# A hybrid encoder layer on eight cores: in-place inputs of the first forward tile, another backward order, one pool of PSUM banks, another tail

## The chip, the cores and the metric

The kernel runs on one Trainium2 chip, on all 8 cores at once; each core computes one element of the batch and shares nothing with the others. Each core has five engines with programs of their own: TensorE (PE, matmuls into eight PSUM banks of 128x512 float32), VectorE (DVE), ScalarE (ACT), GpSimd (POOL, here for memory sets and for DMAs of the software queue) and SyncE (SP, here for DMAs of the hardware queue alone). The metric is the device time in microseconds of the slowest core.

## The reference, cut to what matters

```python
# per core: x (4096, 1024) float32, mem (256, 1024), one layer
n = rms_norm(x)
q_r, fz_f, fz_b, i_r, g_r, q_a, k_a, v_a, gate_r, gate_a = split(n @ w_in)
o = scan_forward(silu(q_r), fz_f, i_r) + scan_backward(silu(q_r), fz_b, i_r)
y_rec = (rms_norm(o) * silu(g_r)) @ w_br_rec        # 4 heads of 128, gated linear recurrence
y_att = window_attention(rotary(q_a), rotary(k_a), v_a, |i-j| <= 128, sink) @ w_br_att
h = x + (sigmoid(gate_r) * y_rec + sigmoid(gate_a) * y_att) @ w_out
h = h + memory_attention(rms_norm(h), rms_norm(mem))
u, g = split(rms_norm(h) @ w_up)                    # 2 x 2816 columns
h = h + (silu(conv3(g)) * u) @ w_down               # conv over neighbouring positions
out = rms_norm(h)
```

## The kernel before, in words

The sequence is cut into NT = 8 tiles of T = 512 positions; the features lie on the partitions (8 groups of 128, KC = 8). Five functions write one program for each engine (`pe_program` from L393, `act_program`, `dve_program`, `pool_program`, `sp_program`), and all walk the same list `order`, made by hand in `stage_order` (L180 to L235). An engine runs its part of each stage in the order of that list, so an instruction that waits holds everything behind it on its engine. Engines meet only through semaphores.

**Backward half.** Eight tiles, from the end of the sequence to its start. Of each tile the input x is normed (`n1S`: squares on ACT, L742; `n1M`: a matmul with ones on PE, L431, then Ln and Exp on ACT, L750 and L752; `n1N`: the multiplications on DVE, L984), projected with weights that stay in SBUF (`qr`, `fz`, `ir`, `kv`; L421, L461, L475), and the backward scan of the tile before it (`sc(i-1, 0..4)`: masked scores L1097, states L1112 and L1115 on DVE, their bfloat16 copies L834 on ACT) is laid between its projections. `e1`, `e1s`, `e2`, `e3` prepare the decays (L784, L1035, L1074, L1082), `an` the rotary angles, `mk` projects one eighth of the memory's keys and values. The normed inputs lie in turn in `nA` and `nF`. The normed input, silu(q), v, the attention's k and v, the angles and the backward outputs go to DRAM scratch (ntscr, sqscr, vscr, kscr, vvscr, rotscr, obscr) and come back in the forward half.

**Forward half.** Eight tiles in the sequence's order. Of a tile: `fz` (reads the normed input back from `nA`), attention (`q`, `at`), the forward scan (`sc`, DVE L1090 adds the backward outputs from `BQ`), `gr`, `og1`, `og2`, eight merge stages `m`, `wo`, norm, memory attention (`mq`, `mh`, `mo`). The 22 up stages of the tile before (`up`: two projections of 8 matmuls into two banks, then convolution, gate and product on ACT and DVE; the product L1236 frees the first bank) and the 8 down stages of the tile before that (`dn`) are laid between them, then `fin`, the final norm. After the last tile come its 22 ups, its 8 downs, its final norm, and `ep`: the last position's column, which the convolution delays by one, is computed by streaming the 11 pieces of the down weights once more for matmuls with one column each (`down` L686 to L693, DVE L1274).

**PSUM.** `take` (L399) deals banks from two rings of four, each in turn: ring Y for the scans of the backward half and for up, down and the final norm of the forward half, ring X for all else. A bank dealt is waited for until its last reader is done, whichever of the four comes next.

**Queues.** SP's queue carries the weight pieces of the forward half (two rings in `WR`, A of 4 slots, B of 3, 512 KB each, L1496, issued when a slot is freed), the loads of x in the backward half and all stores to scratch. POOL's queue carries at the start the five direct weight loads that cast float32 to bfloat16 (L1311, issued at once), the 33 casts of the other weights into `wscr` in DRAM (L1317), the loads from scratch (L1358 to L1381, L1419, L1427), the loads of x in the forward half and the stores of the output. The first forward tile's normed input, v, silu(q) and k/v are loaded at the end of the backward half (`mk(7)`, L1343 to L1350), its backward outputs in `kT(8)` (L1413).

Of the kernel before, what the change touches and what calls it, by code (L numbers as in the profile page):

```python
# [5 lines left out]
F32 = mybir.dt.float32  # L6
# [175 lines left out]
def stage_order(NT):  # L182
# [4 lines left out]
    for i in range(NT):  # L187
        y = [("sc", i - 1, p) for p in range(5)] if i else []
        for name in ("qr", "kT", "sc", "fz", "e1", "sc", "ir", "nk", "e1s", "kv", "sc", "e2", "n1S", "an", "sc", "e3", "n1M", "sc", "mk"):
# [4 lines left out]
            elif name == "nk":  # L194
                order += [("nkS", 0), ("nkM", 0)] if i == 0 else []
            elif name in ("n1S", "n1M", "an"):
# [27 lines left out]
    order += [("uf", NT - 1)] + down(NT - 1)  # L224
    order += [("finS", NT - 1), ("ep", 0), ("finM", NT - 1), ("epS", 0), ("epM", 0)]
# [9 lines left out]
def build_program(SEQ):  # L235
# [94 lines left out]
    nbuf = lambda idx: nA if idx % 2 == 0 else nF  # L330
# [24 lines left out]
    def squares_home(kind, k):  # L355
        if kind in ("n1", "nk"):
            return MGb[:, 4 + k, :] if k < 4 else XF[:, 14 + k, :]
        return LFb[:, k, 0:T]
# [34 lines left out]
    def pe_program():  # L393
        pe = Lane(nc.tensor)
        PE = nc.tensor
        at = {"pos": 0, "X": 0, "Y": 0}
# [27 lines left out]
        def norm_M(kind, t):  # L424
            q = nq(kind, t)
            N = MEM if kind == "nk" else 1 if kind == "ep" else T
            ps = take("Y" if kind in ("fin", "ep") else "X", ("ms", q), S("rs"), 2 * q + 1)
# [5 lines left out]
        def fz(u):  # L433
            if u < 8:
                pe.wait_ge(S("w_fzb"), 16)
            else:
                pe.wait_ge(S("nld"), 16 * (u - 7))
            for hd in range(4):
# [40 lines left out]
        def mk(i):  # L479
            pe.wait_ge(S("mkl"), 16 * (i + 1))  # L480
            pe.wait_ge(S("nrm"), 8 * nq("nk", 0) + 8)
            ps = take("X", ("mk", i), S("mkc"), i + 1)
# [10 lines left out]
        def kT(u):  # L493
# [3 lines left out]
            for half in range(2):  # L497
                ps = take("X", ("kT", u, half), S("ktok"), 2 * u + half + 1)
# [7 lines left out]
        def scan_out(u, p):  # L506
            pi, qt, v = pair_of(u, p), scan_home(u), vt_home(u)
            o_done = (S("obc"), 4 * u + p + 1) if u < 8 else (S("osum"), 4 * (u - 8) + p + 1)
            pso = take("Y" if u < 8 else "X", ("o", u, p), *o_done)
# [14 lines left out]
        def sc(u, p):  # L524
# [4 lines left out]
            ring = "Y" if u < 8 else "X"  # L529
            pi, kq, v = pair_of(u, p), scan_home(u), vt_home(u)  # L530
            psA = take(ring, ("A", u, p), S("atm"), 4 * u + p + 1)
# [10 lines left out]
            for ci in (2 * p, 2 * p + 1):  # L542
                n = 8 * u + ci
                p0 = 64 * (chunk_of(u, ci) % 2)
                psU = take(ring, ("Up", n), S("U"), n + 1)
# [5 lines left out]
        def q(ti, half):  # L551
            for j in (2 * half, 2 * half + 1):
                r = 8 + 4 * ti + j
                w = weights("A", f"q{j}", S("qa"), 2 * r + 2)
                for i in range(2):
                    ps = take("X", ("r", r, i), S("rt"), 2 * r + i + 1)
# [1038 lines left out]
```

## Time and profile before

| | us |
|---|---|
| profiled execution, device time | 3198.98 |
| its span, slowest core (7) | 3197.4 |
| spans of the eight cores | 3162.3 to 3197.4 |
| median of 3 runs (lowest, highest) | 3202.66 (3185.78, 3213.31) |
| mean granted TensorE clock, all cores | 0.900 to 0.908 |

The rows below are of the slowest core in the profiled execution, in microseconds from the span's start. A timeline row gives start, duration, engine, line, operation, output and inputs, shapes, the number of instructions merged into it, and in brackets the idle time before it with what ended it. A waits row gives the waiting engine and line, what it waited for, the total, the number of waits and the longest. The granted clock is 1.0 at 2.4 GHz and 0.5 at 1.2 GHz.

### The profile page before, as it was taken

To read this page: it belongs to the slowest core of one execution; us is meant where nothing else is said; L and a number is where in the kernel's file an instruction comes from. 1 tells how busy PE (TensorE), PEld (TensorE's weight loads), DVE (VectorE), ACT (ScalarE), POOL (GpSimd) and SP (SyncE) were. 2 spreads that over 40 slices of the span, in tenths; PEclk is the share of its full clock that TensorE was granted. 3 is DMA by queue.
4 is the path that set the end of the run, shared out by engine and by line. 5 is a ranking of instruction groups with operands and counts; after the bars stand their busy time and mean duration, and the time that the engine had idled before them with its cause. 6 is when DMAs were issued, how large, how long until landed. Compare 5 with 4: busy or idle time off the path is not lost.

```text
span 3197.4 us, 42366 instructions; the slowest of 8 cores (3162.3 to 3197.4 us)
## 1 busy us (share of the span) xinstructions
PE 2567.2 (80%) x13252; PEld 1166.5 (36%) x13252; DVE 1742.4 (54%) x3104; ACT 1329.3 (42%) x2307; POOL 72.9 (2%) x136
## 2 busy tenths in 40 slices
PE   3667767368779988998899799979997999789774
PEld 1333334123334443443344334434343444334332
DVE  1665665443555465565556555565555656555451
ACT  2555564333443534444344525352534353434221
POOL 0000000000000000000000000000000000000000
PEclk9877878579789999998999899989998999899997
DMA  7768759894334435543644364427442743363434
GB/s 177 143 142 159 156 123 191 136 141 137 106 104 139 139 118 156 160 139 105 163 140 138 99 177 134 150 85 186 137 138 78 204 139 119 91 179 90 119 107 145
DMA packets 120118, 438.79 MB, mean 137 GB/s; under 512 B 11968, under 2 KB 14304, under 8 KB 113248
## 3 DMA queue, kind: packets, MB, share of 16 engines
q1 hardware_dynamic: 97888, 330.32, 34.9%
q0 software_dynamic: 22016, 105.76, 18.1%
q8 instruction: 116, 1.90, 0.2%
q14 instruction: 98, 0.80, 0.1%
HBM read 430.18 MB, written 82.35 MB: 160 GB/s over the span
## 4 chain that ended last, share of the span: by engine, by line
PE 57%; DVE 15%; DMA 12%; ACT 9%; issue 7%; DVEq 1%; ACTq 0%; SPq 0%; POOL 0%; POOLq 0%
PE ps L421 42%; PE ps L692 9%; DMA sb_WR<-wscr 7%; DVE sb_cF L1233 1%; DVE sb_Vs L1112 1%; DMA sb_par<-par 1%; DVE sb_XF L1236 1%; DVE sb_nA L984 1%; DMA obscr<-sb_cF 1%; ACT ps L910 1%; PE ps L431 1%; DMA sb_oatok<-pos 1%; DVE sb_BQ L1035 1%; ACT L910 1%; DVE sb_cF L1249 1%
## 5 line engine op out<-in xcount | busy, mean ns | idle before, releaser
L421 PE MATMUL ps<-sb_nF,sb_WR 128*128 128x512 bf16 x3136 | 780.0, 404 | 135.4 <-DVE sb_XF L1236 119.4
L421 PE MATMUL ps<-sb_nA,sb_WR 128*128 128x512 bf16 x2880 | 690.5, 395 | 62.9 <-DMA sb_WR<-wscr 38.9
L421 PEld LDWEIGHTS ps<-sb_nF,sb_WR 128*128 128x128 bf16 x3136 | 316.2, 103 | 571.8 <-issue 265.3
L421 PEld LDWEIGHTS ps<-sb_nA,sb_WR 128*128 128x128 bf16 x2880 | 288.3, 101 | 444.9 <-issue 139.7
L421 PE MATMUL ps<-sb_XA,sb_WR 128*128 128x512 bf16 x1536 | 352.3, 383 | 8.8 <-DVE sb_XA L1171 4.0
L692 PE MATMUL ps<-sb_XF,sb_WR 128*128 128x512 bf16 x1408 | 317.5, 382 | 30.4 <-DVE sb_XF L1236 15.7
L1233 DVE SCALAR_TENSOR_TENSOR sb_cF<-ps,sb_cF 128x512 f32<-128x512 f32 x176 | 121.1, 688 | 246.0 <-ACT ps L910 246.0
L421 PEld LDWEIGHTS ps<-sb_XA,sb_WR 128*128 128x128 bf16 x1536 | 151.5, 99 | 196.2 <-issue 21.2
L692 PEld LDWEIGHTS ps<-sb_XF,sb_WR 128*128 128x128 bf16 x1408 | 134.4, 98 | 205.2 <-issue 53.6
L859 ACT ACTIVATE sb_PT<-ps 128x512 bf16<-128x512 f32 x188 | 98.8, 600 | 257.5 <-PE ps L588 257.1
L924 ACT COPY sb_ucar<-ps 128x1 f32<-128x1 f32 x176 | 27.8, 158 | 404.6 <-PE ps L421 401.1
L1181 DVE SCALAR_TENSOR_TENSOR sb_MG<-sb_MG,ps 128x512 f32<-128x512 f32 x128 | 87.2, 687 | 171.1 <-PE ps L421 171.1
L834 ACT CAST sb_S<-sb_Vs 128x512 bf16<-128x512 f32 x126 | 77.6, 616 | 242.8 <-DVE sb_Vs L1112 242.8
L881 ACT ACTIVATE sb_MG<-ps 128x512 f32<-128x512 f32 x128 | 76.3, 597 | 235.7 <-PE ps L421 235.7
L742 ACT ACTIVATE sb_LF<-sb_hT 128x512 bf16<-128x512 f32 (+1 forms) x200 | 111.7, 611 | 107.8 <-DVE sb_hT L1263 40.6
L910 ACT ACTIVATE ps<-sb_cF 128x512 f32<-128x512 f32 x176 | 105.3, 598 | 116.4 <-DVE sb_cF L1251 115.7
L1249 DVE SCALAR_TENSOR_TENSOR sb_cF<-ps,sb_cwh,sb_cF 128x511 f32<-128x511 f32 x176 | 131.9, 750 | 19.6 <-DVE sb_cF L1247 0.9
L1251 DVE SCALAR_TENSOR_TENSOR sb_cF<-ps,sb_cwh,sb_cF 128x510 f32<-128x510 f32 x176 | 131.7, 748 | 18.9
L926 ACT ACTIVATE sb_cF<-ps,sb_cwh 128x512 f32<-128x512 f32 x176 | 139.7, 794 | 0.2
L1263 DVE TENSOR_TENSOR sb_hT<-sb_hT,ps 128x512 f32<-128x512 f32 x64 | 43.9, 686 | 152.0 <-PE ps L692 152.0
L1236 DVE TENSOR_TENSOR sb_XF<-sb_cF,ps 128x511 bf16<-128x511 f32 x176 | 119.7, 680 | 0.2 <-issue 0.2
L1247 DVE TENSOR_TENSOR sb_cF<-sb_cF,sb_bnd 128x2 f32<-128x2 f32 x176 | 27.8, 158 | 160.4 <-ACT sb_cF L926 160.4
(192 smaller groups left out, 2873.7 us busy)
## 6 DMA issues: line engine op xcount, KB each, us to landing
sb_WR<-wscr SPq DMA_DIRECT2D x531, 512.0 KB, 3.8
wscr<-wall POOLq DMA_DIRECT2D x32, 1024.0 KB, 20.6
sb_hT<-x SPq DMA_DIRECT2D x8, 2048.0 KB, 30.3
sb_hT<-x POOLq DMA_DIRECT2D x7, 2048.0 KB, 14.5
out<-sb_hT POOLq DMA_DIRECT2D x6, 2048.0 KB, 20.0
obscr<-sb_cF SPq DMA_DIRECT2D x32, 256.0 KB, 10.9
sb_nA<-ntscr POOLq DMA_DIRECT2D x8, 1024.0 KB, 6.6
sb_BQ<-obscr POOLq DMA_DIRECT2D x8, 1024.0 KB, 6.9
```

Source lines behind the costliest of these rows:

```text
L421: mm = PE.matmul(ps[:, 0:N], w[:, o + k * 128:o + k * 128 + 128], rhs(k), start=(k == 0), stop=(k == nk - 1))
L692: mm = PE.matmul(ps[:, 0:N], dnw["w"][:, f % 16 * 128:f % 16 * 128 + 128], rhs(k), start=(k == 0), stop=(k == JF - 1))
L742: act(squares_home(kind, k)[:, 0:N], src[:, k, c0:c0 + N], AF.Square).then_inc(S("sq"), 1)
L834: copy(S16[:, n % 2], Vs[:, :, :]).then_inc(S("s16"), 1)
L859: act(PT[:, kvh * 3 + s, :], PS[bank_of["sc", a, kvh, s]][:, :], AF.Exp, scale=0.125).then_inc(S("pexp"), 1)
L910: act(PS[bank_of["pg", i]][:, :], cF[:, i % 3, :], AF.Tanh).then_inc(S("gt"), 1)
L926: act(cF[:, i % 3, :], pg[:, :], AF.Identity, scale=cwh[:, 44 + jf:45 + jf], bias=cwh[:, 66 + jf:67 + jf]).then_inc(S("c0"), 1)
L1181: stt(t, t, 1.0, PS[bank_of[y, e]][:, :], ALU.add, ALU.mult).then_inc(S("mg"), 1)
L1233: stt(cc, PS[bank_of["pg", i]][:, :], 1.0, cc, ALU.add, ALU.mult).then_inc(S("si"), 1)
L1236: tt(XF[:, jf, 1:T], cc[:, 1:T], PS[bank_of["pu", i]][:, 0:T - 1], ALU.mult).then_inc(S("fx"), 1)
L1249: stt(cc[:, 1:T], pg[:, 0:T - 1], cwh[:, 22 + jf:23 + jf], cc[:, 1:T], ALU.mult, ALU.add).then_inc(S("cv"), 1)
L1251: stt(cc[:, 2:T], pg[:, 0:T - 2], cwh[:, jf:jf + 1], cc[:, 2:T], ALU.mult, ALU.add).then_inc(S("cv"), 1)
```

## The change

1. The banks are one pool of eight: `take` picks the bank whose last reader stands earliest in the order, and waits for that.
2. In a backward tile the next tile's squares and sums (`n1S`, `n1M`) come before `ir` and its multiplications (`n1N`) between `e1s` and `kv`; they came late in the tile, with `n1N` last, behind `n1M`.
3. POOL's direct weight loads wait until the first tile of x has landed.
4. The last backward tile's normed input lies in `nA` (the two buffers are swapped) and the first forward tile reads it there; its backward outputs stay in `cF` and two rows of `XF`, and DVE adds them from there. The two stores and the two loads are gone.
5. The other loads from scratch move from POOL's queue to SP's, at given stages.
6. `ep` goes ahead of the last tile's downs; each of their matmuls is followed by one with a single column and the same weights into a second bank. The second pass over the down weights is gone.

```diff
-        for name in ("qr", "kT", "sc", "fz", "e1", "sc", "ir", "nk", "e1s", "kv", "sc", "e2", "n1S", "an", "sc", "e3", "n1M", "sc", "mk"):
+        for name in ("qr", "kT", "sc", "fz", "e1", "nk", "n1S", "sc", "n1M", "ir", "e1s", "n1N", "kv", "sc", "e2", "an", "sc", "e3", "sc", "mk"):
...
-    order += [("uf", NT - 1)] + down(NT - 1)
-    order += [("finS", NT - 1), ("ep", 0), ("finM", NT - 1), ("epS", 0), ("epM", 0)]
+    order += [("uf", NT - 1), ("ep", 0)] + down(NT - 1)
+    order += [("finS", NT - 1), ("epS", 0), ("finM", NT - 1), ("epM", 0)]
...
-    nbuf = lambda idx: nA if idx % 2 == 0 else nF
+    nbuf = lambda idx: nF if idx % 2 == 0 else nA
+    ob_home = lambda g: XF[:, 18:20, :].rearrange("p a n -> p (a n)").bitcast(F32) if g == 4 * NT - 1 else cF[:, g % 3, :]
...
-        def take(ring, key, sem, n):
-            b = (4 if ring == "X" else 0) + at[ring] % 4
-            at[ring] += 1
+        def take(key, sem, n, last=None):
+            b = min(range(8), key=lambda i: bank_free.get(i, (-1, 0))[0:2])
             if b in bank_free:
-                pe.wait_ge(*bank_free[b])
-            bank_free[b] = (sem, n)
+                pe.wait_ge(*bank_free[b][2:])
+            at["taken"] += 1
+            bank_free[b] = (at["pos"] if last is None else last, at["taken"], sem, n)
...
+            last = where[("up", ti, jf + 1) if jf + 1 < JF else ("uf", ti)]
+            ps = take(("pu", i), S("fx"), i + 1, last)
...
+            if ti == NT - 1:
+                pe.wait_ge(S("actl"), 4)
+                psl = take(("dl", j), S("h3"), 8 * ti + j + 1)
...
+                if ti == NT - 1:
+                    mm = PE.matmul(psl[:, 0:1], w, actl[:, k:k + 1], start=(k == 0), stop=(k == JF - 1))
...
+                if u == 8:
+                    ve.wait_ge(S("obc"), 4 * NT)
+                    ob = ob_home(4 * NT - p)
+                else:
+                    ve.wait_ge(S("obld"), 16 * (u - 8))
+                    ob = BQ[:, p - 1, :]
+                tt(TH[:, p - 1, :], PS[bank_of["o", u, p - 1]][:, :], ob, ALU.add).then_inc(S("osum"), 1)
...
+        po.wait_ge(S("xl0"), 16)
         direct("qr", 4096, WR[:, 4096:8192])
...
+        def n_load(ti):
+            sp.wait_ge(S("nst0"), 64)
+            sp.wait_ge(S("nst1"), 48)
+            sp.wait_ge(S("va"), 8)
+            sp.wait_ge(S("mq"), 8 * ti)
+            dma(out=nA[:], in_=nts_d[ti]).then_inc(S("nld"), 16)
...
+        def kT(u):
+            if u > 8:
...
+                sp.wait_ge(S("qt"), 4 * u + 4)
+                dma(out=BQ[:], in_=ob_d[4 * ti:4 * ti + 4].rearrange("q p n -> p q n")).then_inc(S("obld"), 16)
...
+        def mk(i):
+            if i + 1 == NT:
+                sp.wait_ge(S("hgo"), 28)
+                v_load(0)
+                sq_load(0)
+                kv_load(0)
```

On SP the other loads stand in `att` at its last step (angles, k and v), in `sc(u, 4)` (v), in the second half of `mq` (normed input) and in the last `mh` (silu(q)).

## Rows read from the trace of the kernel before

**Rows 1.** The page: span, and busy time of each engine.

```profile
span 3197.4 us, 42366 instructions; the slowest of 8 cores (3162.3 to 3197.4 us)
...
PE 2567.2 (80%) x13252; PEld 1166.5 (36%) x13252; DVE 1742.4 (54%) x3104; ACT 1329.3 (42%) x2307; POOL 72.9 (2%) x136
```

**Rows 2.** Waits of the whole run: engine, line waited for: us, times, longest.

```profile
PE ps L421 <- DVE sb_XF L1236: 119.4, 50, 5.1
...
PE ps L596 <- DVE sb_oatok L1150: 62.1, 23, 5.0
```

**Rows 3.** DMA issues of the whole run: count, KB each, median us to landing.

```profile
wscr<-wall POOLq DMA_DIRECT2D x32, 1024.0 KB, 20.6
...
sb_hT<-x POOLq DMA_DIRECT2D x7, 2048.0 KB, 14.5
...
sb_BQ<-obscr POOLq DMA_DIRECT2D x8, 1024.0 KB, 6.9
```

**Rows 4.** Timeline of the start, VectorE: start, duration, instruction, idle before it.

```profile
42.24 0.17 DVE L1283 TENSOR_TENSOR sb_sm<-sb_par 128x8 f32<-128x8 f32 x1 [42.24 <-DMA sb_par<-par]
...
105.48 2.49 DVE L1074 SCALAR_TENSOR_TENSOR sb_XA<-sb_TH,sb_LF 128x512 bf16<-128x512 f32 x4
```

**Rows 5.** Timeline of the start, TensorE.

```profile
52.77 11.66 PE L421 MATMUL ps<-sb_nA,sb_WR 128*128 128x512 bf16 x32 [3.79 <-DVE sb_nA L984]
...
100.28 2.14 PE L431 MATMUL ps<-sb_MG,sb_conb 128*128 128x512 bf16 x4 [11.56 <-ACT sb_MG L742]
```

**Rows 6.** Timeline, the fourth backward tile, VectorE.

```profile
234.08 5.38 DVE L984 SCALAR_TENSOR_TENSOR sb_nF<-sb_hT,sb_par,sb_RS 128x512 bf16<-128x512 f32 x8
...
258.87 0.69 DVE L1097 TENSOR_TENSOR sb_ATm<-ps,sb_con 128x512 bf16<-128x512 f32 x1 [5.48 <-PE ps L535]
...
263.56 0.69 DVE L1112 TENSOR_TENSOR sb_Vs<-sb_U,sb_gam 128x512 f32<-128x512 f32 x1 [2.54 <-ACT sb_S L834]
...
273.38 1.29 DVE L1011 TENSOR_TENSOR sb_PT<-ps,sb_rot 128x512 f32<-128x512 f32 x2
...
290.75 0.69 DVE L1112 TENSOR_TENSOR sb_Vs<-sb_U,sb_gam 128x512 f32<-128x512 f32 x1 [3.00 <-ACT sb_S L834]
```

**Rows 7.** Timeline, the same tile, ScalarE.

```profile
283.42 2.17 ACT L742 ACTIVATE sb_MG<-sb_hT 128x512 bf16<-128x512 f32 x4
```

**Rows 8.** Timeline, end of the seventh backward tile, VectorE.

```profile
478.11 2.49 DVE L1074 SCALAR_TENSOR_TENSOR sb_XA<-sb_TH,sb_LF 128x512 bf16<-128x512 f32 x4
```

**Rows 9.** Timeline, first forward tile, TensorE.

```profile
542.30 8.44 PE L421 MATMUL ps<-sb_nA,sb_WR 128*128 128x512 bf16 x32 [3.10 <-DMA sb_nA<-ntscr]
...
643.09 0.82 PE L579 MATMUL ps<-sb_Vw,sb_PT 128*128 128x65 bf16 x12 [26.86 <-DVE sb_TH L1090]
...
706.63 3.57 PE L421 MATMUL ps<-sb_nA,sb_WR 128*128 128x512 bf16 x8 [10.13 <-DMA sb_WR<-wscr]
```

**Rows 10.** Timeline, first forward tile, GpSimd's queue.

```profile
633.32 0.79 POOL L1419 DMA_DIRECT2D sb_BQ<-obscr  x1 [27.85 <-DMA obscr<-sb_cF]
```

**Rows 11.** Timeline, third forward tile, TensorE.

```profile
1219.40 3.61 PE L421 MATMUL ps<-sb_nF,sb_WR 128*128 128x512 bf16 x16 [3.54 <-DVE sb_XF L1236]
...
1236.47 3.57 PE L421 MATMUL ps<-sb_nF,sb_WR 128*128 128x512 bf16 x8 [4.83 <-DVE sb_XF L1236]
```

**Rows 12.** Timeline, third forward tile, VectorE.

```profile
1220.94 2.73 DVE L1171 SCALAR_TENSOR_TENSOR sb_XA<-sb_TH,sb_sm,sb_XA 128x512 bf16<-128x512 f32 x4
```

**Rows 13.** Waits of TensorE in 2909 to 3197 us.

```profile
PE ps L421 <- DVE sb_XF L1236: 28.7, 17, 4.8
```

**Rows 14.** Timeline of the tail, TensorE.

```profile
3105.69 18.80 PE L692 MATMUL ps<-sb_XF,sb_WR 128*128 128x512 bf16 x80 [5.57 <-DVE sb_XF L1236]
...
3140.87 7.07 PE L692 MATMUL ps<-sb_XF,sb_WR 128*128 128x512 bf16 x32 [1.50 <-DMA sb_WR<-wscr]
3150.98 0.54 PE L692 MATMUL ps<-sb_actl,sb_WR 128*128 128x1 bf16 x16 [3.05 <-DVE sb_actl L1274]
...
3175.29 0.56 PE L692 MATMUL ps<-sb_actl,sb_WR 128*128 128x1 bf16 x16 [0.69 <-DMA sb_WR<-wscr]
```

More of the change, by code:

```diff
@@ L426, in norm_M @@
             N = MEM if kind == "nk" else 1 if kind == "ep" else T
-            ps = take("Y" if kind in ("fin", "ep") else "X", ("ms", q), S("rs"), 2 * q + 1)
+            ps = take(("ms", q), S("rs"), 2 * q + 1)
             pe.wait_ge(S("conb"), 16)
@@ L481, in mk @@
             pe.wait_ge(S("nrm"), 8 * nq("nk", 0) + 8)
[L482 removed]
+            ps = take(("mk", i), S("mkc"), i + 1)
             for b in range(2):
@@ L497, in kT @@
             for half in range(2):
-                ps = take("X", ("kT", u, half), S("ktok"), 2 * u + half + 1)
+                ps = take(("kT", u, half), S("ktok"), 2 * u + half + 1)
                 psb = ps[:, :].bitcast(BF16)
@@ L508, in scan_out @@
             o_done = (S("obc"), 4 * u + p + 1) if u < 8 else (S("osum"), 4 * (u - 8) + p + 1)
-            pso = take("Y" if u < 8 else "X", ("o", u, p), *o_done)
+            pso = take(("o", u, p), *o_done)
             pe.wait_ge(S("atm"), 4 * u + p + 1)
@@ L528, in sc @@
                 return
-            ring = "Y" if u < 8 else "X"
             pi, kq, v = pair_of(u, p), scan_home(u), vt_home(u)
-            psA = take(ring, ("A", u, p), S("atm"), 4 * u + p + 1)
+            psA = take(("A", u, p), S("atm"), 4 * u + p + 1)
             pe.wait_ge(S("qt"), 4 * u + 4)
@@ L544, in sc @@
                 p0 = 64 * (chunk_of(u, ci) % 2)
-                psU = take(ring, ("Up", n), S("U"), n + 1)
+                psU = take(("Up", n), S("U"), n + 1)
                 for hd in range(4):
@@ L648, in mh @@
                 for mc in range(2):
-                    ps = take("X", ("mss", e, mc), S("mp"), 2 * e + mc + 1)
+                    ps = take(("mss", e, mc), S("mp"), 2 * e + mc + 1)
                     for dc in range(2):
@@ L1274, in ep @@
             tt(actl[:], bnd[:, 0, :], bnd[:, 1, :], ALU.mult).then_inc(S("actl"), 1)
-            h = hp(NT - 1)
-            for j in range(8):
-                ve.wait_ge(S("dn"), 8 * NT + j + 1)
-                w = h[:, j, H0 + T - 1:H0 + T]
-                tt(w, w, PS[bank_of["dn", 8 * NT + j]][:, 0:1], ALU.add).then_inc(S("h3"), 1)
         ve.wait_ge(S("par"), 16)
@@ L1423, in q @@
                 cast(S("qa"), 16 + 4 * half + 1)
-            if half == 1 and ti + 1 < NT:
-                po.wait_ge(S("rost"), 16 * NT)
-                po.wait_ge(S("ro"), 8 + 4 * ti + 4)
-                dma(out=rot[:], in_=rot_d[ti + 1]).then_inc(S("rold"), 16)
         def att(ti, k, kvh):
@@ L1476, in sp_program, with v_load, sq_load, kv_load @@
         at_stage = {}
+        def n_load(ti):
[4 more added lines that the diff above has]
+            dma(out=nA[:], in_=nts_d[ti]).then_inc(S("nld"), 16)
+        def v_load(ti):
+            sp.wait_ge(S("vst0"), 64)
+            sp.wait_ge(S("vst1"), 64)
+            sp.wait_ge(S("hgo"), 28 if ti == 0 else 4 * (8 + ti))
+            dma(out=vtok[:], in_=vs_d[ti]).then_inc(S("vld"), 16)
+        def sq_load(ti):
+            sp.wait_ge(S("sqst0"), 64)
+            sp.wait_ge(S("sqst1"), 64)
+            sp.wait_ge(S("mss"), 8 * ti)
+            dma(out=XA[:, 0:4, :], in_=sqs_d[ti]).then_inc(S("sqld"), 16)
+        def kv_load(ti):
+            sp.wait_ge(S("kwst"), 16 * NT)
+            sp.wait_ge(S("vwst"), 16 * NT)
+            sp.wait_ge(S("sc"), sc_end(ti - 1))
+            sp.wait_ge(S("pv"), 8 * ti)
+            w0 = 4 * ti - 1
+            b0, b1 = max(0, w0), min(NBLK, w0 + 6)
+            dma(out=KTw[:, (b0 - w0) * 128:(b1 - w0) * 128], in_=k_d[:, b0 * 128:b1 * 128]).then_inc(S("kwld"), 16)
+            dma(out=Vw[:, b0 - w0:b1 - w0], in_=v_d[:, b0 * 2 * VW:b1 * 2 * VW]).then_inc(S("vwld"), 16)
+        def kT(u):
+            if u > 8:
+                ti = u - 8
+                for b in range(3):
+                    sp.wait_ge(S(f"obst{b}"), 16 * ob_stores(b))
+                sp.wait_ge(S("qt"), 4 * u + 4)
+                dma(out=BQ[:], in_=ob_d[4 * ti:4 * ti + 4].rearrange("q p n -> p q n")).then_inc(S("obld"), 16)
+        def att(ti, k, kvh):
+            if k == 5 and ti + 1 < NT:
+                sp.wait_ge(S("rost"), 16 * NT)
+                sp.wait_ge(S("ro"), 8 + 4 * ti + 4)
+                dma(out=rot[:], in_=rot_d[ti + 1]).then_inc(S("rold"), 16)
+                kv_load(ti + 1)
+        def mq(ti, half):
+            if half == 1 and ti + 1 < NT:
+                n_load(ti + 1)
+        def mh(ti, h):
+            if h == 4 and ti + 1 < NT:
+                sq_load(ti + 1)
+        def mk(i):
[4 more added lines that the diff above has]
+                kv_load(0)
         first = {"A": [("fz", 32, ("fz", 7)), ("fz", 32, ("fz", 7)), ("qr", 32, ("qr", 7)), ("qr", 32, ("qr", 7))],
@@ L1535, in sc @@
         def sc(u, p):
-            if u < 8 and p > 0:
+            if u >= 8 and p == 4 and u + 1 < 2 * NT:
+                v_load(u - 7)
+            if u < 7 and p > 0:
                 g = 4 * u + p - 1
```

146 lines of the change are left out of this document (49 added, 97 removed).

## The prediction

> **What bounds the kernel now.** I read the page first, then the waits of TensorE, then timelines of four stretches. TensorE is busy 80% of the span and no other engine over 54% [rows 1], but the five parts of the run have different limits, so each is priced from its own stretch. The reader is to see in the timelines what ended the wait ahead of each row.
>
> In the start, VectorE's first instruction comes at 42.24, when the small load `par` lands behind everything that was issued with it [rows 4]; the first projection starts at 52.77 [rows 5]. In the backward half the end of `e3` falls at 107.97 in tile 0 and at 480.60 in tile 6 (starts plus 2.49) [rows 4, 8]: six periods of 62.1. TensorE waits in all of them; what ends last is the in-order chain of VectorE with ScalarE, which is followed below. In the first forward tile, TensorE stands still once for 26.86 and waits three times for transfers [rows 9]. In the other forward tiles it is near its work, and its largest single wait is for the product that frees a bank: 119.4 us in 50 waits, of which 28.7 lie after 2909, among the last 22 ups [rows 2, 13]. In the tail, 16 one-column matmuls at a time wait for weight pieces [rows 14].
>
> **Start: -31.** With x alone on the queues, 2 MB land in at most 14.5 (the load of x in mid-run, beside other traffic [rows 3]), so at about 16 with issue, and `par` right behind. The chain from there to the first projection was 52.77 - 42.24 = 10.5, which gives 26 against 52.77. The weights, issued at 16, must then be there too. The nearest rows for their first megabyte are 20.6 for a cast one in mid-run and 6.9 for an uncast one [rows 3]; I take 10, nearer to the second, since little else is on the queues then. So 26.8 is gained; I give back 4 for `ir` and `kv`, whose weights now land late: -23 (with the 20.6, -12). In tile 0 the second tile's norm was on the path as well: TensorE idled 11.56 ahead of it at 100.28 [rows 5]. Now it comes before `ir`, and `qr(1)` is done when `e3(0)` ends, which was some 10 late: -8. Bounds: 0 for both, if the weights arrive as late as before, and -40.
>
> **Backward tiles: +26.** Measured from the end of the previous `e3` (234.1 in rows 6). Before, VectorE multiplied the norm (5.38), `qr` followed it on TensorE, and the scores of the second scan stage came at 258.87 - 234.1 = 24.8, after a wait of 5.48 for TensorE. Now `qr` needs no norm, but it starts on a TensorE that was idle: 32 such matmuls took 11.66 after an idle stretch [rows 5] and 8.44 at 542.30 [rows 9]; I take 10. So the scores come at 21.4, which gains 3.4. The squares, 2 x 2.17 on ScalarE [rows 7], now stand ahead of the state copies (S16) of this scan stage, and VectorE waits for one there, 2.54 before [rows 6]. That eats the gain: its second L1112 falls at 30 instead of 29.5. `e1s` is unchanged (263.56 to 273.38 in rows 6), then 5.38 of norm are added where VectorE used to go straight to `kv`. TensorE's norm sums wait for the squares as well, and `ir` and `kv` behind them are late by 1.5 more than VectorE. What goes is the wait of 3.00 for a state copy behind the squares at 290.75 [rows 6]. Sum: 0.5 + 5.4 + 1.5 - 3.0 = +4.4 a tile, 6 tiles, +26. The last tile has no norm to make: -3. Bounds per tile: +7 if TensorE is as slow through `ir` as in the 11.66, -3 if `qr` runs as in the 8.44 and the norm falls into VectorE's wait for `kv`. I take the middle of the chain as written; this is the least certain term.
>
> **First forward tile: -25.** The 26.86 at 643.09 [rows 9] is VectorE waiting for the backward outputs in `BQ`; POOL issued that load at 633.32 after 27.85 for the last store to land [rows 10]. Both are gone, since DVE reads them where ScalarE put them, and so is the 3.10 for `nA` [rows 9]: 30. What is late next are the ring's weight pieces, 10.13 at 706.63 [rows 9], since the casts into `wscr` (20.6 each, 32 of them [rows 3]) fill the transfers there; removing 4 MB of traffic helps them, but TensorE asks earlier. I give back 5. Bounds: -35 and 0.
>
> **Bank waits of forward tiles: -71.** 119.4 - 28.7 = 90.7 in tiles 1 to 7 [rows 2, 13], 13.0 a tile. I worked one place through, in the third tile. The second up waited 3.54 to 1219.40, because its ring's next bank was held by a product that VectorE does behind `og2`; four other banks were free. With the pool it starts at 1215.86. Half an up then waits 4.83 to 1236.47 [rows 11], for the same reason. Between them the merge needs `og2`, whose last instruction ends at 1220.94 + 2.73 = 1223.67 [rows 12]; the merge's gate projections (3.6 for 16 matmuls) fill the time until then. Both waits go, 8.4, and some 2 for the norm between them, whose end moves the table load on ScalarE. The other three waits of a tile (4.6) hide real data: 1.5 of them. So 11.5 for each of six tiles, 69, and 7 for the tile with one such wait; -76. The loads on SP's queue stand ahead of ring pieces: the 1 MB load takes 6.9 [rows 3], and at one place in each tile a piece is asked for in that time by an engine without cover; with transfers under half busy I take 0.7 a tile, +5. VectorE sees nothing new in this stretch. Bounds: -90.7 and 0.
>
> By the Trainium skill (DMA: Bandwidth & Descriptors, section "Issuing engines are not separate DMA queues") transfers of every issuer run on the same 16 engines and interleave, so a move between issuers changes issue time alone. By that the +5 would be 0, and the prediction 3070. I keep the +5, since a ring piece issued behind the load on one queue no longer runs beside it.
>
> **Last ups: -5.** The 28.7 [rows 13] are slack: the 22 ups follow the recurrence of convolution, gate and product on ACT and DVE. Only the start, where the final norm of the tile before shares the ring, gains; 0 to -10.
>
> **Tail: -20.** The downs end at 3140.87 + 7.07 = 3147.94; the span's end is 49.5 later. Before, the final norm's sums followed the last one-column group, 3175.29 + 0.56, and from there it was 21.6 to the end [rows 1, 14]. Now they follow the downs by about 20, the last square taking part of the add's time: -29.4. On the path come the edge chain ahead of the downs (2, its part in the wait of 3.05) and 176 one-column matmuls, 0.54 / 16 = 34 ns each, 6.0 [rows 14]; with the last column's norm 1.4 more. Upper bound for the extra matmuls: 100 ns each, 17, if they cost as a weight load does; then -8. The 5.57 ahead of the downs [rows 14] is data.
>
> **Sum.** -31 + 26 - 3 - 25 - 71 - 5 - 20 = -129. The profiled execution took 3198.98, so 3070; the median of the runs stands 3.7 above it, and 3075 is predicted.
>
> **Rivals.**
>
> A. The pool gives nothing: each freed wait reappears at the next data, as with the 62.1 for attention outputs that no bank sets [rows 2]. For it: TensorE's stages around the waits read what VectorE writes, and VectorE is the one that is late. Against: 1223.67 in rows 12 is earlier than the merge stage came. 3199 - 8 - 25 + 5 - 20 = 3151, 3155 with the offset.
>
> B. All waits on a product are for want of a bank and all go: 3199 - 8 - 25 + 5 - 119.4 - 20 = 3032, 3035. For it: the same gap repeats in each tile. Against: in the last ups nothing else stands between.
> This is what a rule of the Trainium skill says (Perfetto Trace Analysis, section "Optimization Strategy"): a gap that repeats on the engine that should be saturated can mean too little SBUF or PSUM for the next tile. The trace agrees at 1219.40, and not after 2909.
>
> C. Reading in place doesn't do what it says: with the 26.86 gone, TensorE waits the same time for weight pieces, whose casts set the stretch. For it: the 10.13 in rows 9. Then the term is 0: 3095, 3100.
>
> D. Slower. SP's queue now waits in stage order on `qt`, `mq`, `mss` and `pv`, and every ring piece behind such a wait or behind the 3.9 MB of a tile's loads comes late. At 6.9 a megabyte that is 27 us of queue time per tile. Exposed in each of seven tiles it is 189, in place of the 5: 3199 - 129 - 5 + 189 = 3254, 3258 with the offset. The sign turns at 134 / 7 = 19 us a tile. Against: B's and A's seven slots are filled ahead, and the loads' waits end before the stage's own.
>
> E. The backward order at its upper bound and a slow TensorE in it: +42 in place of +26, with A: 3167, 3171.
>
> **How the numbers follow.** Forecast 0.58, A 0.15, B 0.08, C 0.08, D 0.06, E 0.05. A measurement of this kernel can tell about 1% from no change: 3171 to 3235 is "same". Faster: the forecast, B and C nearly whole and four fifths of A, 0.84. Same: the rest of A, E, and the edges of the others, 0.11. Slower: D, 0.05 of its 0.06. The forecast's own range is 3035 to 3115 (backward -3 to +7 a tile is +-30, the bank term +-20). Taking A in and leaving D, E and most of B out, the range is 3025 to 3165.
>
> **What would show it.** Right: VectorE's first instruction near 16 and the first projection near 26; `e3` periods of 66; no idle time over 12 at the first forward tile's fourth scan stage; L421 waits on L1236 outside the last ups under 20 in total; dn(7) some 6 longer, and no weight load after it. The prediction is wrong if the periods shrink below 62 (the backward term has the wrong sign), if ring pieces, `sb_WR<-wscr`, become TensorE's largest wait (D), or if the 90.7 come back under other names (A).

## The result, and the profile after

The changed kernel took 3044.61 us (median of 4 executions, 3035.9 to 3057.79), the kernel before 3207.98 beside it: a ratio of 0.951, 95% interval 0.947 to 0.955. 3075 was predicted, with a range of 3025 to 3165. The profiled execution took 3046.75 with a span of 3045.2; the sum of the prediction's terms gave 3070 for it. Executions in which the cores of one die ran several per cent longer are left out of all times here.

The page, and the waits of TensorE over the run (engine, line waited for: total, number, longest), kernel after:

```profile
span 3045.2 us, 42269 instructions; the slowest of 8 cores (2971.4 to 3045.2 us)
...
PE 2545.5 (84%) x13252; PEld 1166.1 (38%) x13252; DVE 1734.4 (57%) x3104; ACT 1306.6 (43%) x2293; POOL 41.8 (1%) x81
```

```profile
PE ps L425 <- DMA sb_WR<-wscr: 82.3, 11, 38.6
PE ps L518 <- DVE sb_ATm L1105: 63.2, 16, 8.0
...
PE ps L525 <- ACT sb_S L836: 51.6, 38, 3.0
PE ps L599 <- DVE sb_oatok L1158: 30.9, 8, 4.2
...
PE ps L701 <- DVE sb_actl L1285: 14.9, 1, 14.9
...
PE ps L425 <- DVE sb_XF L1244: 4.6, 1, 4.6
```

TensorE does the same 13252 matmuls; its busy share rises from 80% to 84% because the span is shorter. The wait of L421 (now L425) on the product that frees a bank, 119.4 in [rows 2], is 4.6. The largest wait is now for weight pieces, 82.3 in 11 waits, one of them 38.6.

Where did 152 us of span go? The timelines of all eight cores give the start of `e3` in each tile (the first of its four instructions in [rows 4]) and the start and end of the last two groups of downs. Between these marks lie the stages of the table. Each entry is the median of the eight cores of one profiled execution; the entry of forward tiles 1 to 7 adds two medians, up to the `e3` of the seventh and from there on, and that of the last downs adds those of the downs and of what follows them.

| from one mark to the next | before | after | change | predicted |
|---|---|---|---|---|
| start to e3 of tile 0 | 106.0 | 83.7 | -22.3 | -23 |
| e3 of tile 0 to tile 1 | 62.4 | 59.5 | -2.9 | -8 + 4 |
| five periods, tile 1 to tile 6 | 310.9 | 322.8 | +11.9 | +22 |
| tile 6 to tile 7 | 55.0 | 50.8 | -4.2 | -3 |
| first forward tile (e3 of backward tile 7 to e3 of forward tile 1) | 316.3 | 306.6 | -9.8 | -25 |
| forward tiles 1 to 7, up to the downs of the seventh | 2081.3 | 1996.1 | -85.2 | -71 |
| those downs | 42.4 | 42.7 | +0.2 | 0 |
| last 22 ups, with the edge chain after | 123.6 | 107.2 | -16.4 | -5 + 2 |
| last downs and the end | 91.7 | 68.6 | -23.1 | -22 |

The start, kernel after, VectorE and TensorE (start, duration, instruction, idle before it and what ended it):

```profile
15.85 0.17 DVE L1289 TENSOR_TENSOR sb_sm<-sb_par 128x8 f32<-128x8 f32 x1 [15.85 <-DMA sb_par<-par]
```

```profile
18.36 2.15 PE L435 MATMUL ps<-sb_MG,sb_conb 128*128 128x512 bf16 x4 [18.36 <-ACT sb_MG L744]
...
28.44 18.22 PE L425 MATMUL ps<-sb_nF,sb_WR 128*128 128x512 bf16 x64 [6.06 <-DMA sb_WR<-wall]
```

This answers [rows 4, 5]: `par` is there at 15.85 instead of 42.24, and the first projection starts at 28.44 instead of 52.77. The last 6.06 of it TensorE waits for the first weights, so these now set the start, 2.4 later than the 26 of the prediction.

The fourth backward tile, kernel after, VectorE, then ScalarE. It answers [rows 6, 7]; the previous `e3` ends at 214.3:

```profile
236.08 0.69 DVE L1105 TENSOR_TENSOR sb_ATm<-ps,sb_con 128x512 bf16<-128x512 f32 x1 [8.40 <-PE ps L538]
...
244.81 0.69 DVE L1120 TENSOR_TENSOR sb_Vs<-sb_U,sb_gam 128x512 f32<-128x512 f32 x1 [6.58 <-ACT sb_S L836]
...
254.58 5.39 DVE L987 SCALAR_TENSOR_TENSOR sb_nF<-sb_hT,sb_par,sb_RS 128x512 bf16<-128x512 f32 x8
259.88 1.28 DVE L1014 TENSOR_TENSOR sb_PT<-ps,sb_rot 128x512 f32<-128x512 f32 x2
```

```profile
239.95 2.17 ACT L744 ACTIVATE sb_MG<-sb_hT 128x512 bf16<-128x512 f32 x4
242.03 2.17 ACT L744 ACTIVATE sb_XF<-sb_hT 128x512 bf16<-128x512 f32 x4
244.11 0.60 ACT L836 CAST sb_S<-sb_Vs 128x512 bf16<-128x512 f32 x1
```

The scores of the second scan stage come 21.7 after that `e3`'s end (24.8 before, 21.4 predicted). The two groups of squares run on ScalarE from 239.95 to 244.20, ahead of the state copy at 244.11, and VectorE waits 6.58 for that copy (2.54 before). Then the norm's 5.39 stand in VectorE's list between `e1s` and `kv`. In exchange, VectorE has no wait over 0.2 in this tile's last two scan stages, where it waited 3.00.

### The profile page after: what moved, and what is told of

Read it like the earlier page. It is cut to its first block, busy times and chain, and to the rows that moved or that the text cites. A ratio compares the mean times of both kernels' runs of the same rounds, so it can differ in the third digit from the quotient of the medians.

```text
span 3045.2 us, 42269 instructions; the slowest of 8 cores (2971.4 to 3045.2 us)
## 1 busy us (share of the span) xinstructions
PE 2545.5 (84%) x13252; PEld 1166.1 (38%) x13252; DVE 1734.4 (57%) x3104; ACT 1306.6 (43%) x2293; POOL 41.8 (1%) x81
## 4 chain that ended last, share of the span: by engine, by line
PE 56%; DVE 16%; ACT 9%; DMA 9%; issue 8%; another core or an unknown queue 1%; DVEq 1%; ACTq 0%; SPq 0%; POOL 0%
PE ps L425 40%; PE ps L701 9%; DMA sb_WR<-wscr 7%; DVE sb_Vs L1120 1%; DVE sb_cF L1257 1%; DVE sb_cF L1241 1%; DVE sb_XF L1244 1%; PE ps L435 1%; ACT ps L913 1%; ACT L913 1%; DVE sb_nA L987 1%; DVE sb_BQ L1038 1%; DMA sb_hT<-x 1%; ACT L906 1%
## 5 line engine op out<-in xcount | busy, mean ns | idle before, releaser
L425 PE MATMUL ps<-sb_nA,sb_WR 128*128 128x512 bf16 x2880 | 707.9, 402 | 64.6 <-DMA sb_WR<-wscr 38.0
L425 PE MATMUL ps<-sb_nF,sb_WR 128*128 128x512 bf16 x3136 | 740.7, 394 | 16.4 <-DMA sb_WR<-wall 6.1
L425 PEld LDWEIGHTS ps<-sb_nF,sb_WR 128*128 128x128 bf16 x3136 | 315.1, 101 | 414.8 <-issue 88.0
L425 PEld LDWEIGHTS ps<-sb_nA,sb_WR 128*128 128x128 bf16 x2880 | 291.6, 102 | 458.1 <-issue 172.3
L425 PE MATMUL ps<-sb_XA,sb_WR 128*128 128x512 bf16 x1536 | 354.5, 385 | 68.5 <-DMA sb_WR<-wscr 38.6
L425 PEld LDWEIGHTS ps<-sb_XA,sb_WR 128*128 128x128 bf16 x1536 | 151.1, 99 | 260.2 <-issue 88.1
L913 ACT ACTIVATE ps<-sb_cF 128x512 f32<-128x512 f32 x176 | 105.4, 599 | 137.5 <-DVE sb_cF L1259 136.9
L927 ACT COPY sb_ucar<-ps 128x1 f32<-128x1 f32 x176 | 27.4, 156 | 297.0 <-PE ps L425 294.3
L1120 DVE TENSOR_TENSOR sb_Vs<-sb_U,sb_gam 128x512 f32<-128x512 f32 x126 | 86.6, 687 | 55.2 <-ACT sb_S L836 45.8
L1123 DVE TENSOR_TENSOR sb_U<-sb_Vs,ps 128x512 f32<-128x512 f32 x126 | 86.7, 688 | 24.9 <-DVE sb_Vs L1120 21.4
## 6 DMA issues: line engine op xcount, KB each, us to landing
wscr<-wall POOLq DMA_DIRECT2D x32, 1024.0 KB, 16.4
out<-sb_hT POOLq DMA_DIRECT2D x6, 2048.0 KB, 21.4
```

What stands on the lines that cost most here:

```text
L425: mm = PE.matmul(ps[:, 0:N], w[:, o + k * 128:o + k * 128 + 128], rhs(k), start=(k == 0), stop=(k == nk - 1))
L913: act(PS[bank_of["pg", i]][:, :], cF[:, i % 3, :], AF.Tanh).then_inc(S("gt"), 1)
L1120: tt(Vs[:, :, :], U[:, :, :], gam[:, u % 2, :, c:c + 1].to_broadcast([128, 4, 128]), ALU.mult).then_inc(S("V"), 1)
L1123: tt(U[:, :, :], Vs[:, :, :], psr, ALU.add).then_inc(S("U"), 1)
```

## The experiments

Beside each time stands what the stages of the table became, again as medians of eight cores; the changed kernel's own are in the table. Kernels that are compared without a ratio can have run on different chips; a difference under 10 us of the whole is not read from those.

**The pool alone**, on the kernel before:

```diff
-            b = (4 if ring == "X" else 0) + at[ring] % 4
...
+            b = min(range(8), key=lambda i: bank_free.get(i, (-1, 0))[0:2])
...
```

> The kernel before with the one pool of banks alone. Theory: the pool is what shortens forward tiles 1 to 7 (84.5 us shorter to the seventh tile's downs) and the last 22 ups (20 us), whatever the other edits do: 3208 - 100 = about 3105, the waits of L421 on the product that frees a bank under 20 us in total, the pitch of the last ups 4.14 instead of 4.54. Rival A: the freed waits come back at the next data, and the forward tiles got shorter through the loads' move to SP: 3190 to 3210. Rival: the pool also changes the backward half (periods 65 instead of 62.1): 3120.

It took 3076.5 and 3094.9 (two executions). Stages: the backward half as before (periods 61.8), first forward tile 306.3 (-10), forward tiles 1 to 7 1992.4 (-89), last ups 105.3 (-18), tail 92.2. So the pool is worth 117, three quarters of the whole, and rival A is out. The waits of L422 on the product are 6.7 in all.

**Two rings again**, on the changed kernel, the same question from the other side:

```diff
-            b = min(range(8), key=lambda i: bank_free.get(i, (-1, 0))[0:2])
...
+            b = (4 if ring == "X" else 0) + at[ring] % 4
...
```

> The changed kernel with the two rings of four banks again. Theory: the pool is worth the same here as alone on the kernel before (first forward tile 10, tiles 1 to 6 73, the last tile 16, the last ups 18): 3045 + 107 to 117 = about 3155, with waits of 110 to 120 for the product that frees a bank. Rival: part of that gain needs or repeats the other edits (reading in place): 3120 to 3140.

3153 (3140.8 to 3164.6), ratio to the kernel before 0.980 (0.974 to 0.987). First forward tile 309.6 (4 more than the changed kernel on the same chip), tiles 1 to 7 2081.6 (+87), last ups 125.8 (+18), backward half unchanged. The waits of TensorE over the run, two rings:

```profile
PE ps L428 <- DVE sb_XF L1247: 125.1, 48, 5.1
PE ps L521 <- ACT sb_cF L845: 124.3, 16, 11.6
PE ps L428 <- DMA sb_WR<-wscr: 77.8, 9, 37.0
PE ps L602 <- DVE sb_oatok L1161: 61.3, 23, 5.0
```

The 125.1 is the 119.4 of [rows 2] come back, and costs some 109 of the span (4 + 87 + 18). The second row, banks held by the copies of the backward outputs, costs nothing in the backward half: from tile 0 to tile 7 it takes 432.6 with it and 433.2 without. The last row is the 62.1 for attention outputs in [rows 2]; with the pool alone it is 31.0 in 8 waits, and 30.9 in the changed kernel. So half of it went with the pool, though its row names no bank. In return, 22.8 of waits that the same product ends are new at other lines of the changed kernel: 11.3 at L599, 9.6 at L666, 1.9 at L518.

Why the last ups gained 18, which the prediction took for slack, shows on ScalarE. One up on TensorE and ScalarE before, then one on ScalarE after, gate L910 and carries L924 (now L913, L927):

```profile
3060.18 3.61 PE L421 MATMUL ps<-sb_nF,sb_WR 128*128 128x512 bf16 x16 [1.33 <-DVE sb_XF L1236]
```

```profile
3062.18 0.60 ACT L910 ACTIVATE ps<-sb_cF 128x512 f32<-128x512 f32 x1 [2.34 <-DVE sb_cF L1251]
3063.89 0.16 ACT L924 COPY sb_ucar<-ps 128x1 f32<-128x1 f32 x1 [1.10 <-PE ps L421]
```

```profile
2931.40 0.60 ACT L913 ACTIVATE ps<-sb_cF 128x512 f32<-128x512 f32 x1 [2.59 <-DVE sb_cF L1259]
2931.94 0.15 ACT L927 COPY sb_ucar<-ps 128x1 f32<-128x1 f32 x1
```

Before, ScalarE waited 1.10 for TensorE between the gate and the next up's carries: the gate projection came late because TensorE had waited 1.33 for a bank. The two alternate through the bank, so TensorE's "slack" wait was a link of the recurrence. Afterwards ScalarE goes on at once, and the ups follow each other at 4.14 instead of 4.4 to 4.7 by turns (the gates' products on VectorE at 3094.81, 3099.21 and 3103.88). TensorE runs ahead and waits 14.93 at the end, which is shown in the tail below.

**The old backward order**, on the changed kernel:

```diff
-        for name in ("qr", "kT", "sc", "fz", "e1", "nk", "n1S", "sc", "n1M", "ir", "e1s", "n1N", "kv", "sc", "e2", "an", "sc", "e3", "sc", "mk"):
+        for name in ("qr", "kT", "sc", "fz", "e1", "sc", "ir", "nk", "e1s", "kv", "sc", "e2", "n1S", "an", "sc", "e3", "n1M", "sc", "mk"):
```

> The changed kernel with the order of the backward half from before (squares and sums of the next norm late in the tile, multiplications last). Theory: the new order costs 3.1 us a tile through the norm's multiplications between e1s and kv and the squares ahead of the state copies: periods of e3 back to 62.1, the backward half about 10 us shorter, 3045 - 10 = 3035, faster than both. Rival: the longer periods come from the pool or from a lower granted TensorE clock, not from the order: periods stay near 65, time 3045 or, with the first projection of each tile late again, 3055.

3014.9 to 3032.6, ratio 0.946 (0.933 to 0.959). The periods fall to 61.5, so the pool did not make them long, but the order; the granted clock from tile 0 to tile 7 is 0.79 to 0.80 in both kernels (medians of the cores). VectorE in that kernel:

```profile
236.16 0.69 DVE L1105 TENSOR_TENSOR sb_ATm<-ps,sb_con 128x512 bf16<-128x512 f32 x1 [5.47 <-PE ps L538]
...
240.86 0.69 DVE L1120 TENSOR_TENSOR sb_Vs<-sb_U,sb_gam 128x512 f32<-128x512 f32 x1 [2.55 <-ACT sb_S L836]
...
250.69 1.29 DVE L1014 TENSOR_TENSOR sb_PT<-ps,sb_rot 128x512 f32<-128x512 f32 x2
```

The wait for the state copy is 2.55 again, and `kv` follows `e1s` without the norm. At the two ends the old order loses: tile 0 to 1 takes 62.4 instead of 59.5 and tile 6 to 7 54.8 instead of 50.8. The backward half from tile 0 on is 424.7 against 433.0. So the new order costs 8 there in all; the ratio's interval is too wide to confirm that in the whole.

**Loads from scratch on GpSimd's queue**, on the changed kernel:

```diff
+            po.wait_ge(S("mq"), 8 * ti)
...
-            sp.wait_ge(S("mq"), 8 * ti)
...
-        stage = {"n1N": n1N, "an": an, "qr": qr, "ir": ir, "kv": kv, "sc": sc, "kT": kT, "at": att, "mq": mq, "mh": mh, "mk": mk}
+        stage = {"n1N": n1N, "an": an, "qr": qr, "ir": ir, "kv": kv, "sc": sc}
```

> The changed kernel with the loads from scratch issued on GpSimd's queue as before (the in-place reads stay). Theory of the prediction: the move costs 5 us or nothing, so 3040 to 3045. Rival: on GpSimd's queue the loads wait behind casts and stores of the output, and the move is a good part of the gain of the forward tiles: 3060 or more.

3004.6 and 3013.2, ratio 0.942 (0.922 to 0.963): neither answer; both executions are shorter than any of the changed kernel, though the intervals overlap. The first forward tile takes 291.3 instead of 306.6, tiles 1 to 7 1975 instead of 1996. Only the first of these is read as an effect: with the same loads and the old backward order (below), tiles 1 to 7 took 2000.

**Only the loads of the angles, of k and v and of the scan's v on GpSimd's queue**, beside **the changed kernel** on one chip:

```diff
+            if half == 1 and ti + 1 < NT:
+                po.wait_ge(S("rost"), 16 * NT)
...
-        def att(ti, k, kvh):
-            if k == 5 and ti + 1 < NT:
-                sp.wait_ge(S("rost"), 16 * NT)
...
```

The angles' load is thereby also issued at an earlier stage, in the second half of `q`, as in the experiment before.

> The changed kernel with the loads of the angles, of k and v for the attention and of v for the scan on GpSimd's queue; the normed input, silu(q) and backward outputs stay on SP's. Theory: in the first forward tile these loads land in 37 to 64 us behind casts, and weight pieces stand behind them in SP's queue; moved away, the wait of 38 for a piece falls under 10 and the tile goes from 306 to about 293: 3032 in all. Rival: what shortened that tile with all loads on GpSimd's queue was that the loads held the casts back there, or the silu(q) load of the tile: 300 to 306.

> The changed kernel itself, beside the next three on one chip. Expected 3035 to 3055 as measured before; by stages (median of the eight cores) 306 for the first forward tile, 1745 for tiles 1 to 6.

The changed kernel: 3047.4, first forward tile 305.4. With these loads moved: 3030.2 to 3042.3, ratio to before 0.946 (0.941 to 0.950), first forward tile 293.8. TensorE's first stretch of that tile, kernel after, and DMA issues between 560 and 720 (count, KB each, median us to landing):

```profile
638.91 3.57 PE L425 MATMUL ps<-sb_XA,sb_WR 128*128 128x512 bf16 x8 [6.53 <-DVE sb_XA L1179]
...
648.45 3.61 PE L425 MATMUL ps<-sb_nA,sb_WR 128*128 128x512 bf16 x16 [0.62 <-DMA sb_WR<-wscr]
690.71 3.45 PE L425 MATMUL ps<-sb_XA,sb_WR 128*128 128x512 bf16 x8 [38.65 <-DMA sb_WR<-wscr]
```

```profile
wscr<-wall POOLq DMA_DIRECT2D x11, 1024.0 KB, 31.8
sb_WR<-wscr SPq DMA_DIRECT2D x14, 512.0 KB, 12.6
...
sb_rot<-rotscr SPq DMA_DIRECT2D x1, 512.0 KB, 47.5
...
sb_Vw<-vvscr SPq DMA_DIRECT2D x1, 198.0 KB, 64.4
sb_KTw<-kscr SPq DMA_DIRECT2D x1, 192.0 KB, 58.6
```

SP's queue, and the one weight piece that is issued between 632 and 640:

```profile
624.10 0.43 SPq L1454 DMA_DIRECT2D sb_Vw<-vvscr  x1
```

```profile
sb_WR<-wscr SPq DMA_DIRECT2D x1, 512.0 KB, 58.0
```

Waits of TensorE for weight pieces in 520 to 860, kernel before, then kernel after:

```profile
PE ps L421 <- DMA sb_WR<-wscr: 21.9, 4, 10.1
```

```profile
PE ps L425 <- DMA sb_WR<-wscr: 49.6, 3, 38.6
```

Three small loads, 0.9 MB, take 47.5 to 64.4 there beside eleven casts of 31.8 each. The last lands at 624.10 + 64.4 = 688.5. The weight piece issued next behind it, at 632.46, lands at 690.5, and TensorE, which has waited 38.65 for it, goes on at 690.71. A wait of 33.8 to 40.3 for a piece stands there on each of the eight cores. With the loads on GpSimd's queue TensorE waits in 520 to 800:

```profile
PE ps L425 <- DMA sb_WR<-wscr: 32.6, 7, 6.3
```

The single wait is gone, on all eight cores, and 7 small ones remain on this one. So where these loads are issued is worth 12. What does it is not settled between two readings: that the pieces no longer stand behind the loads, or that the loads now hold back the casts behind them on GpSimd's queue (the casts of that stretch took a median of 44.7 to land, and 32.3 in the changed kernel on the same chip). In tiles 1 to 7, where there are no casts, moving the loads changed nothing that can be told apart: 1987.8 here against 1994.3.

**Reading through DRAM**, on the changed kernel: both stores and both loads of the first forward tile's inputs back, the loads on SP's queue:

```diff
-                if u == 8:
-                    ve.wait_ge(S("obc"), 4 * NT)
-                    ob = ob_home(4 * NT - p)
-                else:
-                    ve.wait_ge(S("obld"), 16 * (u - 8))
-                    ob = BQ[:, p - 1, :]
+                ve.wait_ge(S("obld"), 16 * (u - 7))
+                ob = BQ[:, p - 1, :]
```

> The changed kernel with the first forward tile's normed input and backward outputs through DRAM again (stores and loads back, loads on SP's queue). The prediction's step: 25 us slower, 3070. Rival C of the prediction, as the trace after suggests (a wait of 38.6 for a weight piece in this tile): the casts and the pieces behind them set the stretch, so the loads hide behind that and the time stays within 10 of 3045.

3054.3 to 3075.2, ratio 0.953 (0.948 to 0.958). The first forward tile takes 325.8, 19 more. Waits of VectorE in 515 to 850:

```profile
DVE sb_TH L1093 <- DMA sb_BQ<-obscr: 51.0, 1, 51.0
```

The wait of 26.86 in [rows 9] is 51.0 when its load goes through SP's queue. So reading in place is worth 19 with the loads on that queue, and not the whole 51.0: TensorE's waits for weight pieces in this stretch are 7.6 here and 49.6 in 520 to 860 of the changed kernel. Against the kernel before, the changed kernel's tile got only 10 shorter. The pool alone makes these 10 (316.3 to 306.3). The kernel with all loads on GpSimd's queue is 15 shorter again (291.3), and the move to SP's queue takes 12 to 15 back. Those 15 are a difference of two kernels that also differ in the backward order, the start and the tail; reading in place on GpSimd's queue was not tried alone.

**More casts in the backward half**, on the changed kernel:

```diff
-            if i % 2:
-                cast(S("qa"), 2 * i + 1)
+            cast(S("qa"), 2 * i + 1)
```

> The changed kernel with a cast of weights in every backward tile's kv stage instead of every second one, so four of the casts leave the first forward tile. Theory: transfers of that tile are full of casts, and the pieces and the k/v loads stand behind them; with 4 fewer at 8 to 10 us of all engines each the wait of 38.6 for a piece goes, 20 to 35 us faster, 3010 to 3025. Rival: the wait is set by the order of transfers in SP's queue alone: 3045. Or the backward half, with transfers 75% busy, gets longer by as much: 3045 to 3060.

3003.8, 3005.9 and 3019.3, ratio 0.938 (0.933 to 0.942), whose interval lies clear of the changed kernel's. The first forward tile takes 276.1 (-30), the first backward period 68.8 (+9). This line beats both kernels.

**Weights at once**, on the changed kernel:

```diff
-        po.wait_ge(S("xl0"), 16)
```

> The changed kernel without GpSimd's wait for the first tile of x ahead of the direct weight loads. Theory: x, par and the weights share the transfers again, VectorE's first instruction goes from 15.9 back to about 42, the end of the first e3 from 83 to 105: 22 us slower, 3067. Rival: the weights, not x, set the first projection (it waited 6.1 for them), so that they come earlier and give most of it back: under 10 us, 3050.

3056.6 to 3072.0, ratio 0.954 (0.951 to 0.957). Start to `e3` of tile 0: 106.2; all else as in the changed kernel. VectorE's first instruction:

```profile
41.66 0.17 DVE L1289 TENSOR_TENSOR sb_sm<-sb_par 128x8 f32<-128x8 f32 x1 [41.66 <-DMA sb_par<-par]
```

**The old tail**, on the changed kernel:

```diff
-    order += [("uf", NT - 1), ("ep", 0)] + down(NT - 1)
-    order += [("finS", NT - 1), ("epS", 0), ("finM", NT - 1), ("epM", 0)]
+    order += [("uf", NT - 1)] + down(NT - 1)
+    order += [("finS", NT - 1), ("ep", 0), ("finM", NT - 1), ("epS", 0), ("epM", 0)]
```

> The changed kernel with the tail from before (the last column in a pass of its own over the down weights). Theory: the tail is worth what its stretch shows, 49.5 + 42.3 against 21.8 + 46.1 + 2.1: 22 us, so 3067. Rival: the output's last transfer or the other edits set the end, so less than 10: 3050.

3067.3 to 3083.8, ratio 0.963 (0.950 to 0.975). Last ups 105.2, downs and end 90.3: 195.5 against 175.8, so the new tail is worth 20. The changed kernel's tail, TensorE:

```profile
2977.28 0.58 PE L701 MATMUL ps<-sb_XF,sb_WR 128*128 128x512 bf16 x1 [14.93 <-DVE sb_actl L1285]
2977.66 0.21 PE L703 MATMUL ps<-sb_actl,sb_WR 128*128 128x1 bf16 x1
```

```profile
3022.89 0.38 PE L701 MATMUL ps<-sb_XF,sb_WR 128*128 128x512 bf16 x1
3023.11 0.16 PE L703 MATMUL ps<-sb_actl,sb_WR 128*128 128x1 bf16 x1
...
3023.37 1.67 PE L435 MATMUL ps<-sb_LF,sb_conb 128*128 128x512 bf16 x7
```

It answers [rows 14]: 21.9 from the last downs' end to the span's end in place of 49.5. A pair of matmuls starts every 0.24 (3022.89 to 3023.13); the downs take 46.6 (median) instead of 42.2. Over 176 one-column matmuls 4.4 is 25 ns each: the 34 of the prediction was a little high, and 100 is out.

**Two combinations.** The old order and all loads on GpSimd's queue:

> The changed kernel with both suspected losses undone: the old order of the backward half, and the loads from scratch on GpSimd's queue. Theory: the two add, 8 to 12 us for the order and 36 to 42 for the queue: 3045 - 47 = 2998, and the first forward tile has no wait over 10 for a weight piece. Rival: the low time of the run with the loads on GpSimd's queue was a lucky placement of transfers: 3020 to 3040.

3039.2 to 3057.0, ratio 0.948 (0.944 to 0.952), which misses the expectation. The first forward tile has its 295.9, but start to tile 0 took 87.8, tile 0 to 1 64.7, and tiles 1 to 6 1754 where the kernel with the loads alone had 1730.

A mixed order (new in tiles 0 and 6, old in the others), all loads on GpSimd's queue, and a cast in every kv stage:

> The changed kernel with three edits: loads from scratch on GpSimd's queue (first forward tile -12), a cast in every backward kv stage (first forward tile -30, first backward period +9), and the new backward order only in the first and the next-to-last tile, the old one in the others (2.5 less in each of five periods). If they add: 3045 - 12 - 21 - 10 = about 3002. Rival: casts and loads on one queue hold each other back, so that the first forward tile stays near 290 and the time at 3015 to 3030.

3022.0 and 3032.2, ratio 0.943 (0.937 to 0.949). The first forward tile falls to 265.8, but the first backward period grows to 75.9. VectorE in 80 to 165:

```profile
DVE sb_PT L1016 <- DMA kscr<-sb_KTw: 24.5, 1, 24.5
```

VectorE waits 24.5 for a store of k: on SP's queue it was issued behind a load of x, which took 67.8 in that stretch (27.8, the median of two, in the changed kernel). That the added cast beside it made it so long was argued from this, not tried alone. So the gains don't add: what the first forward tile gained, the first backward tiles partly lost.

## Why the prediction was right, and where it was not

The total was 23 to 30 too high (3070 against 3046.75 for the profiled execution, 3075 against 3044.61). The pool was rightly taken as the largest term. That the whole came so close is in part luck: the first forward tile gave 15 less than its term, the backward periods cost 10 less than theirs, and banks and last ups gave 28 more.

Of the signs that were to show it right, most came: `par` at 15.85, periods of 64.5 for 66, 4.6 of waits for a bank at L425 for "under 20", downs 4.4 longer for 6, no weight load after them; the first projection came at 28.44 for 26. But one sign of being wrong came too: ring pieces are TensorE's largest wait, 82.3. It was to point to rival D, in which every tile pays. Of the 82.3, 49.6 lie in the first forward tile, and tiles 1 to 7 got faster; so the sign did not tell D from rival C, and D's cost did not come.

- **Start, -23**: -22.3, and undone alone +22.5. The chain of 10.5 behind `par` held; the weights, taken at 10, were issued at 16.11 and used at 28.44, 12.3 later, and ended the wait.
- **First boundary, -8**: with the period's +4 it should have been -4, and was -2.9.
- **Backward period, +4.4**: +2.4, right in sign, with one step that missed: the lateness of `ir` and `kv` against VectorE (1.5 in the sum) did not come: VectorE goes from the norm to `kv` without a wait at 259.88.
- **First forward tile, -25**: -10. The step that failed is "I give back 5" for weight pieces: TensorE's waits for them went from 21.9 to 49.6 in 520 to 860, one of them 38.65. The pool, which is not in this term, gave the 10 alone; so the term itself came to nothing, as in rival C. C's reason holds in part. The casts fill the stretch, but 12 of the loss came with the move of the loads of the angles, of k and v and of the scan's v to SP's queue, a price that was in no term of that tile.
- **Loads on SP's queue, +5 in tiles 1 to 7**: nothing there, 12 in the first forward tile. The sum put the price where transfers are under half busy, instead of where they are full. The Trainium skill (DMA: Bandwidth & Descriptors, section "Issuing engines are not separate DMA queues") says that the issuer saves only the time of issuing; the runs agree in tiles 1 to 7, and not in the first forward tile, where the same loads on the other queue made 12 (305.4 and 293.8).
- **Banks, -76**: -85 to -89 by three measurements. The sum counted the waits on the product alone; those for attention outputs, which rival A names as set by no bank, halved with the pool as well. Part of this came back, as rival A has it: the 22.8 at other lines, and waits for `og2`, 18.7 (L1179) where there were 4.0 (L1171). In the place that was worked through, the kernel after does the second up and the merge's gates without a wait, and waits 0.94 for `og2`:

```profile
1171.26 9.02 PE L425 MATMUL ps<-sb_nF,sb_WR 128*128 128x512 bf16 x32
1180.11 3.62 PE L425 MATMUL ps<-sb_nA,sb_WR 128*128 128x512 bf16 x16
1184.66 1.89 PE L425 MATMUL ps<-sb_XA,sb_WR 128*128 128x512 bf16 x8 [0.94 <-DVE sb_XA L1179]
```

- **Last ups, -5**: -18. The step that failed is "are slack". A wait that is short and regular was read as hidden behind ACT and DVE, when it was part of their recurrence. Rival B, that all these waits go, was right here, with the ups at 4.14 instead of 4.4 to 4.7. So was the rule of the Trainium skill beside it (Perfetto Trace Analysis, section "Optimization Strategy"), that a repeating gap can mean too little PSUM for the next tile, against the sentence that the trace did not agree after 2909.
- **Tail, -20**: -20 by the experiment with the old tail; the one-column matmuls cost 4.4 for 6.0, and what follows the downs took 21.9 for about 20.

## What to carry to other kernels

A wait that repeats at a steady pitch between two engines is not slack until the pitch is worked out without it; if both sides pass through the same buffer, it is a link of the loop. Put loads on another queue only after looking at what stands behind them on either queue in the stretch where transfers are full, and price the move in that stretch. A change of banks also moves waits whose rows name no bank (here 62.1 to 31.0), so the row of the bank's wait alone does not price it. A stretch that is full of transfers gives back part of whatever wait is removed from it; moving work out of it (here four casts, 30 us, of which 9 came back in the first backward period) was worth more than the reads that were avoided (19).

## What was not expected of the hardware

A load of 192 KB took 58.6 us to land, and one of 198 KB 64.4, with casts running, where a weight piece of 512 KB had a median of 12.6 in the same stretch. The piece issued next behind them took 58.0, so their size alone does not explain it; what made all of them so slow was not measured. Tiles 1 to 6 of profiles with the pool took between 1730 and 1762 (medians) without an edit that explains it; within one execution of the changed kernel, cores 2 and 7 differ by 36 there (1712 and 1748) at mean granted clocks of 0.912 and 0.899. That the clock is the cause was not tried.
